# Seven raw weight places become places of high parts, and both splitting engines run further ahead

## The chip, the cores and the metric

The program runs on the 8 cores of one Trainium2 chip. Each core works on its own 64 tokens of the prompt and 8 tokens of the sample requests (72 rows), and reads every weight matrix from HBM itself; the cores do not exchange anything. The time of an execution is that of its slowest core, in microseconds (us). The engines are PE (TensorE), DVE (VectorE), ACT (ScalarE), POOL (GpSimd) and SP (SyncE, which here issues the weight transfers). TensorE's granted clock is given as a share of its full 2.4 GHz.

## The reference

One layer of a hybrid decoder in fp32: a norm, one input projection whose columns feed a short gated convolution and an mLSTM with a matrix memory, a norm for each group, the output projection, a second norm and a SwiGLU feed-forward network (2048 wide, 5632 hidden).

```python
xn = rmsnorm(x, n1g)
bg, cg, xt, q, k, v, o, ig, fg = split(xn @ w_in)
u = cg * xt
conv = sum(pad(u)[:, j:j + S] * conv_w[j] for j in range(3))
y_conv = rmsnorm(bg * conv, conv_g)
h, C1, n1, m1 = mlstm_chunked(q, k, v, ig + b_i, log_sigmoid(fg + b_f), C0, n0, m0)
# inside: num / max(abs(den), exp(-m)) for every token
y_ml = sigmoid(o) * rmsnorm(h, ml_g)
x = x + concat([y_conv, y_ml]) @ w_out
hn = rmsnorm(x, n2g)
x = x + (silu(hn @ wg) * (hn @ wu)) @ wd
```

The outputs are y for prompt and sample and the new states of the convolution and of the memory.

## The kernel before

**Pieces.** The weights come in 392 pieces of 128 x 1024 fp32 (512 KB), numbered in the order of STREAM. Pieces 0 to 39 are five chunks interleaved: k, and with it q, c0, x0 and b0 (the keys of all 512 tokens, the queries, and the first half of the convolution's three factors). Pieces 40 to 47 are c1, 48 to 55 x1 and 56 to 63 b1, the second half of the convolution. 64 to 95 are v0, v1, o0 and o1 (values and output gates). 96 to 127 are the output projection: its four column blocks out0 to out3, four pieces each for the convolution's half of the rows (96 to 111), then four each for the mLSTM's half (112 to 127). From 128 on come g0 (128 to 135), u0 (136 to 143), and so on through the gate and up matrices, and last the 88 pieces of w_down. SLOT_OF[chunk, j] is the number of a chunk's piece j, LAST[chunk] that of its last one.

**A piece's way.** SP loads it into a raw place (L401). ACT copies it, rounded to the fp32r format, into a place of high parts (`whi`, L874). DVE subtracts this from the raw piece and writes the low part `wlo` over the raw data (L1173). PE multiplies: high by high (L481), high weights by low activations (L482), low weights by high activations (L483). After the last of these the raw place and the high place are free.

**Places.** SBUF is laid out so that dead buffers turn into places of pieces. A table (L304 to L320) has for each stretch of memory how many of its pieces are high places, from which piece on they may be taken (`key`), what has to be done by then (`told`), and the piece until which they may be used. `deal` gives each piece the place that comes free earliest, and notes for SP (raw places) and ACT (high places) what to wait for. SP issues the pieces strictly in order (`load_weights`, L395 to L401): one late place holds up all that follow. It waits for PE through a counter of pieces, and at the end of some chunks for a bank of results.

**How far ahead.** ACT and DVE each run one list of instructions, in the order in which it is written. `ahead(n)` (L870 for ACT, L1168 for DVE) stands in these lists between the other work and splits all pieces up to n that have not been split. Its argument thus sets how many pieces are split before a given other step. Before the change most of them name a piece that is one to four ahead of the piece that PE needs when the step comes (`LOOK` is 4).

**Steps beside the pieces that the change touches.** After the keys ACT copies the transposed results (L982 to L987), takes a root (L993), and DVE makes the gates (`g_u`, L1356). In x1 DVE computes the masks' exponents and masked scores, and the taps of the convolution behind them. After b1, PE mixes the tokens' values (`mixx`, L456, in steps of two banks); ACT and DVE split the result (`ymhi` L1036, `ymlo` L1472, `mixed_low`). DVE computes the denominators in a chain of nine small operations, each waiting for the one before it (L1456 to L1465). In the first half of the output, DVE and ACT take turns in a norm of each head (squares, root, gate), then DVE updates the sample's memory in four steps (`memory8`, L1546), each followed by a wait for its end and the release of its bank, then copies `th` (the transposed heads, from PE L816) into `mixf` (L1554) and makes its low part. In the second half `second_norm` does the norm after the residual.

## Time and profile before

| | before |
|---|---|
| median of 3 runs | 769.36 us (768.43 to 769.5) |
| profiled execution, its own time | 769.85 us |
| its span on core 1, the slowest | 768.2 us (cores 759.2 to 768.2) |
| granted clock, core 1 | 0.973 |
| busy: PE, DVE, ACT | 700.5, 563.6, 477.2 us |
| moved | 215.59 MB, mean 281 GB/s |

The profile is of one execution, on core 1. Busy times are shares of the whole span, in which several stages with different limits follow each other. So the table of stages is read first (busy time of each engine, clock, share of the DMA engines and their rate in each stretch of time), then what an engine waited for in a stretch: a name in square brackets behind a group of instructions is the engine and line whose end let the group start, with the idle time ahead of it.

### The profile page before, as it was taken

What the parts mean: (1) busy time and instruction counts of PE and PEld (TensorE: products, weight loads), DVE (VectorE), ACT (ScalarE), POOL (GpSimd) and SP (SyncE); (2) the same over time, 40 slices, a digit from 0 to 9 for tenths busy, and PEclk for the clock granted to TensorE, in tenths of its full rate; (3) what the DMA queues carried; (4) which work ended last, traced back from release to release, by engine and by line L of the source; (5) the groups of instructions that cost most, each with busy time, mean ns of one, the idle gap of its engine ahead of it and who ended that gap; (6) DMA issues with size and microseconds to landing.
All of it is one profiled execution on the core that took longest, in us unless ns stands there. A gap on an engine that the chain in (4) does not pass through costs nothing.

```text
span 768.2 us, 11810 instructions; the slowest of 8 cores (759.2 to 768.2 us)
## 1 busy us (share of the span) xinstructions
PE 700.5 (91%) x3198; PEld 452.9 (59%) x3198; DVE 563.6 (73%) x671; ACT 477.2 (62%) x557; POOL 32.9 (4%) x81
## 2 busy tenths in 40 slices
PE   2999999889889998697899999999999969999985
PEld 2777677546578884453566666666655535665553
DVE  2664556677656677687699999988878849878775
ACT  3544645564235658266687877777667648766663
POOL 0008000000011210000000000000000000000000
PEclk9999999999899999899899999999999989999999
DMA  8999564264975799699699999999999999999991
GB/s 245 321 334 309 175 207 142 75 199 159 329 252 163 263 305 352 237 279 310 213 324 322 326 343 324 335 335 329 337 321 340 325 336 334 327 335 326 339 330 65
DMA packets 62405, 215.59 MB, mean 281 GB/s; under 512 B 6868, under 2 KB 9172, under 8 KB 62196
## 3 DMA queue, kind: packets, MB, share of 16 engines
q1 hardware_dynamic: 61180, 212.64, 84.4%
q10 hardware_dynamic: 1162, 2.19, 0.8%
q8 instruction: 29, 0.48, 0.2%
q14 instruction: 34, 0.28, 0.2%
HBM read 213.61 MB, written 1.20 MB: 280 GB/s over the span
## 4 chain that ended last, share of the span: by engine, by line
PE 61%; DMA 14%; SPq 8%; DVE 6%; issue 5%; ACT 4%; ACTq 0%; DVEq 0%
PE ps L481 14%; PE ps L483 14%; PE ps L482 14%; DMA raw<-w_down 8%; SPq L401 8%; DMA raw<-w_ffn 5%; PE ps L456 4%; ACT whi L874 3%; DVE wlo L1173 3%; PE ps L539 3%; PE ps L541 3%; PE ps L540 3%; DMA raw<-w_mix 2%; PE ps L745 1%; PE ps L747 1%
## 5 line engine op out<-in xcount | busy, mean ns | idle before, releaser
L1173 DVE TENSOR_TENSOR wlo<-raw,whi 128x1024 fp32r<-128x1024 f32 x392 | 462.2, 1223 | 116.6 <-ACT whi L874 107.2
L874 ACT ACTIVATE whi<-raw 128x1024 fp32r<-128x1024 f32 x392 | 401.5, 1056 | 120.9 <-PE ps L483 32.9
L481 PE MATMUL ps<-whi,xn2hi 128*72 128x512 f32 x352 | 140.3, 399 | 8.4 <-DVE wlo L1173 8.2
L483 PE MATMUL ps<-wlo,xn2hi 128*72 128x512 f32 x352 | 139.7, 397 | 0.0
L482 PE MATMUL ps<-whi,xn2lo 128*72 128x512 f32 x352 | 139.5, 396 | 0.0
L481 PE MATMUL ps<-whi,hhi 128*72 128x512 f32 x176 | 72.2, 410 | 11.1 <-DVE wlo L1173 11.0
L481 PEld LDWEIGHTS ps<-whi,xn2hi 128*72 128x72 f32 x352 | 50.2, 143 | 44.6 <-issue 15.9
L482 PE MATMUL ps<-whi,hlo 128*72 128x512 f32 x176 | 71.4, 406 | 0.0
L483 PE MATMUL ps<-wlo,hhi 128*72 128x512 f32 x176 | 71.3, 405 | 0.0
L483 PEld LDWEIGHTS ps<-wlo,xn2hi 128*72 128x72 f32 x352 | 50.3, 143 | 32.0 <-issue 0.9
L481 PE MATMUL ps<-whi,xohi 128*72 128x512 f32 (+1 forms) x144 | 59.4, 412 | 10.3 <-DVE wlo L1173 10.3
L482 PEld LDWEIGHTS ps<-whi,xn2lo 128*72 128x72 f32 x352 | 50.2, 143 | 29.2 <-issue 0.8
L482 PE MATMUL ps<-whi,xolo 128*72 128x512 f32 (+1 forms) x144 | 57.6, 400 | 0.0
L483 PE MATMUL ps<-wlo,xohi 128*72 128x512 f32 (+1 forms) x144 | 57.6, 400 | 0.0
L481 PEld LDWEIGHTS ps<-whi,hhi 128*72 128x72 f32 x176 | 25.8, 146 | 32.6 <-issue 18.9
L481 PE MATMUL ps<-whi,mixhi 128*72 128x512 f32 x64 | 27.0, 422 | 11.9 <-DVE wlo L1173 11.9
L483 PEld LDWEIGHTS ps<-wlo,hhi 128*72 128x72 f32 x176 | 25.8, 146 | 16.9 <-issue 2.1
L481 PEld LDWEIGHTS ps<-whi,xohi 128*72 128x72 f32 (+1 forms) x144 | 20.9, 145 | 23.7 <-issue 14.2
L482 PEld LDWEIGHTS ps<-whi,hlo 128*72 128x72 f32 x176 | 26.0, 148 | 15.0 <-issue 1.7
L539 PE MATMUL ps<-xThi,whi 128*128 128x512 f32 x64 | 26.9, 420 | 2.3 <-DVE wlo L1173 2.3
L483 PEld LDWEIGHTS ps<-wlo,xohi 128*72 128x72 f32 (+1 forms) x144 | 20.9, 145 | 13.4 <-issue 0.9
L456 PE MATMUL ps<-sm,xr 128*128 128x256 f32 x128 | 28.8, 379 | 0.0
(320 smaller groups left out, 695.8 us busy)
## 6 DMA issues: line engine op xcount, KB each, us to landing
raw<-w_ffn SPq DMA_DIRECT2D x176, 512.0 KB, 18.1
raw<-w_down SPq DMA_DIRECT2D x88, 512.0 KB, 19.1
raw<-w_mix SPq DMA_DIRECT2D x48, 512.0 KB, 9.5
raw<-w_conv SPq DMA_DIRECT2D x48, 512.0 KB, 5.4
raw<-w_out SPq DMA_DIRECT2D x32, 512.0 KB, 10.5
xr<-x_slots SPq DMA_DIRECT2D x4, 1024.0 KB, 15.7
vraw<-w_kvg SPq DMA_DIRECT2D x4, 272.0 KB, 15.9
xo<-x_own SPq DMA_DIRECT2D x1, 576.0 KB
```

What stands on the lines that cost most here:

```text
L401: sp.dma_start(raws[at_of[n]][:].rearrange("p k c -> p (k c)"), arrays[chunk][j]).then_inc(w_in[n % FLIGHT], 16)
L456: mm = lambda out, w, x, k, n: pe.matmul(out, w, x, start=k == 0, stop=k == n - 1)
L481: pe.matmul(out, hi(k), whi[:, kk, c], start=k == 0, stop=False)
L482: pe.matmul(out, lo(k), whi[:, kk, c], start=False, stop=False)
L483: ins = pe.matmul(out, hi(k), wlo[:, kk, c], start=False, stop=k == last)
L539: pe.matmul(out, hi, xhi, start=k == 0, stop=False)
L540: pe.matmul(out, hi, xlo, start=False, stop=False)
L541: return pe.matmul(out, lo, xhi, start=False, stop=last)
L745: pe.matmul(out, hi, whi[:, kk, c], start=False, stop=False)
L747: ins = pe.matmul(out, hi, wlo[:, kk, c], start=False, stop=False)
L874: act.activation(hi_of[piece][:], raws[at_of[piece]][:], ACT.Copy).then_inc(hi_ok, 1)
L1173: tt(los[j][:], raws[j][:], hi_of[piece][:].bitcast(F32), ALU.subtract).then_inc(lo_ok, 1)
```

## The change

**Places.** In four rows of the table, seven raw places become high places: one of S0 to S1 (used until x1), two of D0 to D1 (until c1), two of the three of D0 to D2 (from v0 on until out3; free after four mixed parts instead of two; after out3 all three are raw places again), and two of A0 to W0 (until the values begin to end). The raw ring has 13 places instead of 16 in the keys, and 10 from their end until x1; 17 high places exist instead of 10, 7 of them from the start instead of 4. By the deal, the piece that takes the place of piece 111 is number 134; before, it is 136. Then 135 to 140 take places that are free after `th`. From piece 160 on each piece follows the one 25 back in both versions.

**How far ahead.** The arguments of `ahead` change on ACT and DVE, by one to four pieces, from the keys to the end of the output. In the second half of the output DVE has split 4 and ACT 6 pieces past a column block before the residual work of that block, 3 and 3 before.

**Order.** The first `mixed_low` now stands before the denominators, the second behind them. The four updates of the memory stand in a row, with one wait for all and then the four releases. The copies of `th` stand behind pieces 108 and 109.

```diff
-                (S0, S1, 0, -R1, [], LAST["x1"]),
-                (D0, D1, 0, -R1, [], LAST["c1"]),
+                (S0, S1, 1, -HI, [], LAST["x1"]),
+                (D0, D1, 2, -HI, [], LAST["c1"]),
...
-                (D0, D2, 0, SLOT_OF["v0", 0], [("mixed", 2)], always),
+                (D0, D2, 2, SLOT_OF["v0", 0], [("mixed", 4)], LAST["out3"]),
...
-                (A0, W0, 0, LAST["x1"], [("wide", WIDE_AT["score", ST // 2 - 1] + 1)], SLOT_OF["v0", 3] - 1),
+                (A0, W0, 2, LAST["x1"], [("wide", WIDE_AT["score", ST // 2 - 1] + 1)], SLOT_OF["v0", 3] - 1),
...
+                (D0, D2, 0, LAST["out3"], [("use", USE["out3"] + 1)], always)):
...
             for j in range(PIECES):
                 first = SLOT_OF["k", j]
-                ahead(first + 1)
+                ahead(first + 4)
...
-            ahead(LAST["b1"] + LOOK)
+            ahead(LAST["b1"] + 1)
...
+            mixed_low(0)
+            ahead(LAST["b1"] + 2)
             src, free = use("den")
...
-            mixed_low(0)
             for j in range(1, PIECES):
                 here = SLOT_OF["v0", j]
+                ahead(here - 3)
                 mixed_low(j)
-                ahead(here)
+                ahead(here + 1)
...
-            for i, h in enumerate(HEADS8):
-                src, free = wide_use("memory8", h)
+            for h in HEADS8:
+                src, _ = wide_use("memory8", h)
                 stt(state[:, h, :], state[:, h, :], floor8[:, h, 2 * TS - 1:2 * TS], src[:, 0:DV + 1], ALU.mult,
                     ALU.add).then_inc(memory8_ok, 1)
-                dve.wait_ge(memory8_ok, i + 1)
+            dve.wait_ge(memory8_ok, H)
+            for free in wide_free:
                 dve.sem_inc(free, 1)
-            ahead(SLOT_OF["out2", 3])
+            ahead(SLOT_OF["out3", 1])
...
             for n in range(CH):
                 if n:
-                    ahead(LAST[f"out{n}"] + 1)
-                    second_norm(n - 1, LAST[f"out{n}"] + 2)
-                ahead(LAST[f"out{n}"] + 3)
+                    ahead(LAST[f"out{n}"] + 2)
+                    second_norm(n - 1, LAST[f"out{n}"] + 3)
+                ahead(LAST[f"out{n}"] + 4)
```

Three places show how rows move; `whi` and `wlo` are a piece's two parts, and the numbers behind them are those of places. On ACT at the end of the keys, first before and then after:

```order
L906 ACTIVATE junk,ss<-xr 128x1024 x4
L874 ACTIVATE whi_170<-raw_200 128x1024
L874 ACTIVATE whi_171<-raw_202 128x1024
L874 ACTIVATE whi_172<-raw_204 128x1024
L982 ACTIVATE valsT<-ps 128x512
L984 ACTIVATE keys_56<-ps 16x512
L987 ACTIVATE keysT<-ps 128x512 x2
L874 ACTIVATE whi_206<-raw_176 128x1024
L993 ACTIVATE rr<-ms 128x8
L874 ACTIVATE whi_207<-raw_178 128x1024
L938 ACTIVATE bt<-ps,ro 72x512
```

```order
L907 ACTIVATE junk,ss<-xr 128x1024 x4
L875 ACTIVATE whi_196<-raw_192 128x1024
L875 ACTIVATE whi_171<-raw_174 128x1024
L875 ACTIVATE whi_172<-raw_176 128x1024
L875 ACTIVATE whi_173<-raw_178 128x1024
L984 ACTIVATE valsT<-ps 128x512
L986 ACTIVATE keys_56<-ps 16x512
L989 ACTIVATE keysT<-ps 128x512 x2
L994 ACTIVATE rr<-ms 128x8
L875 ACTIVATE whi_203<-raw_180 128x1024
L875 ACTIVATE whi_204<-raw_182 128x1024
L939 ACTIVATE bt<-ps,ro 72x512
```

One piece more is split after the last squares and before the copies of the keys, and none is left between those copies and the root `rr`.

On DVE behind b1, at the denominators (`dmin` to `fl8c`) and the first two mixed low parts (`ymlo`), before and after:

```order
L1173 TENSOR_TENSOR wlo_223<-raw_222,whi_170 128x1024
L1173 TENSOR_TENSOR wlo_225<-raw_224,whi_171 128x1024
L1456 TENSOR_TENSOR dmin<-ps,consts_s 64x256
...
L1465 TENSOR_REDUCE fl8c<-pick_168 8x4
L1472 SCALAR_TENSOR_TENSOR ymlo<-ps,vecs_s,ymhi 128x4x64 x4
L1173 TENSOR_TENSOR wlo_227<-raw_226,whi_172 128x1024
```

```order
L1171 TENSOR_TENSOR wlo_185<-raw_184,whi_172 128x1024
L1452 SCALAR_TENSOR_TENSOR ymlo<-ps,vecs_s,ymhi 128x4x64 x2
L1171 TENSOR_TENSOR wlo_218<-raw_217,whi_173 128x1024
L1466 TENSOR_TENSOR dmin<-ps,consts_s 64x256
...
L1475 TENSOR_REDUCE fl8c<-pick_168 8x4
L1452 SCALAR_TENSOR_TENSOR ymlo<-ps,vecs_s,ymhi 128x4x64 x2
L1171 TENSOR_TENSOR wlo_220<-raw_219,whi_203 128x1024
```

The first mixed step and piece 65 now stand ahead of the nine operations, the second mixed step and piece 66 behind them.

On DVE in the first half of the output, from the memory's updates (`state_s`) past the copies of `th` (`mixf`), before and after:

```order
L1173 TENSOR_TENSOR wlo_219<-raw_218,whi_244 128x1024
L1546 SCALAR_TENSOR_TENSOR state_s<-state_s,floor_108,ps 128x257 x4
L1173 TENSOR_TENSOR wlo_235<-raw_234,whi_245 128x1024
L1173 TENSOR_TENSOR wlo_183<-raw_182,whi_206 128x1024
L1173 TENSOR_TENSOR wlo_209<-raw_208,whi_207 128x1024
L1173 TENSOR_TENSOR wlo_211<-raw_210,whi_173 128x1024
L1554 TENSOR_TENSOR mixf<-ps,vecs_s 128x288 x2
L1173 TENSOR_TENSOR wlo_213<-raw_212,whi_170 128x1024
L1479 TENSOR_TENSOR mixlo<-mixf,mixhi 128x288 x2
L1173 TENSOR_TENSOR wlo_185<-raw_184,whi_171 128x1024
```

```order
L1171 TENSOR_TENSOR wlo_185<-raw_184,whi_241 128x1024
L1542 SCALAR_TENSOR_TENSOR state_s<-state_s,floor_108,ps 128x257 x4
L1171 TENSOR_TENSOR wlo_187<-raw_186,whi_242 128x1024
L1171 TENSOR_TENSOR wlo_189<-raw_188,whi_204 128x1024
L1171 TENSOR_TENSOR wlo_191<-raw_190,whi_170 128x1024
L1171 TENSOR_TENSOR wlo_193<-raw_192,whi_237 128x1024
L1171 TENSOR_TENSOR wlo_230<-raw_229,whi_238 128x1024
L1171 TENSOR_TENSOR wlo_240<-raw_239,whi_171 128x1024
L1551 TENSOR_TENSOR mixf<-ps,vecs_s 128x288 x2
L1459 TENSOR_TENSOR mixlo<-mixf,mixhi 128x288 x2
L1171 TENSOR_TENSOR wlo_232<-raw_231,whi_205 128x1024
```

The number of pieces between the updates and the copies goes from four to six, and the piece that stood between copies and low parts is now ahead of both.

## Rows read from the trace of the kernel before

**Rows 1.** Stages of core 1: stretch, length, busy (count), clock, DMA share, GB/s

```profile
139.00:168.00 29.00, 22.81 (x105) 13.24 (x104) 22.73 (x50) 19.79 (x25) 0.00 (x0) 1.00 0.46 136
168.00:207.00 39.00, 34.50 (x180) 21.50 (x179) 28.57 (x67) 14.04 (x18) 0.00 (x0) 0.91 0.72 233
207.00:223.00 16.00, 13.70 (x67) 11.92 (x67) 8.88 (x17) 6.27 (x9) 3.23 (x16) 0.89 0.72 257
223.00:289.00 66.00, 66.00 (x392) 54.54 (x391) 44.54 (x56) 38.58 (x49) 11.57 (x48) 1.00 0.78 253
289.00:331.00 42.00, 32.52 (x131) 19.30 (x130) 29.03 (x40) 25.76 (x43) 0.00 (x0) 0.92 0.83 278
331.00:378.00 47.00, 38.87 (x162) 22.29 (x161) 32.45 (x40) 25.77 (x35) 0.00 (x0) 0.93 0.86 277
378.00:754.00 376.00, 361.09 (x1556) 217.08 (x1555) 320.24 (x292) 275.21 (x284) 0.00 (x0) 0.98 0.99 327
```

**Rows 2.** SP's waits, 139 to 331 us: total us, times, longest

```profile
SPq L397 <- PE ps L483: 106.4, 46, 16.4
SPq L397 <- PE ps L456: 22.7, 4, 8.6
```

**Rows 3.** SP's issues around 331 us: start, us, line, what

```profile
308.24 21.64 SPq L401 DMA_DIRECT2D raw<-w_ffn  x8
330.94 0.33 SPq L401 DMA_DIRECT2D raw<-w_ffn  x1
```

**Rows 4.** Page part 2: PE's busy tenths in 40 slices of 19.2 us

```profile
PE   2999999889889998697899999999999969999985
```

**Rows 5.** Page part 6: DMA issues of w_conv, us to landing

```profile
raw<-w_conv SPq DMA_DIRECT2D x48, 512.0 KB, 5.4
```

**Rows 6.** PE in 139 to 168 us: start, busy, [idle ahead, releaser]

```profile
143.91 0.43 PE L481 MATMUL ps<-whi,xohi 128*72 128x512 f32 x1 [0.62 <-DVE wlo L1173]
147.17 0.42 PE L481 MATMUL ps<-whi,xohi 128*74 128x512 f32 x1 [1.34 <-DVE wlo L1173]
161.36 0.43 PE L481 MATMUL ps<-whi,xohi 128*74 128x512 f32 x1 [2.24 <-DVE wlo L1173]
```

**Rows 7.** Page part 5: the two splitting lines, mean ns, idle ahead

```profile
L1173 DVE TENSOR_TENSOR wlo<-raw,whi 128x1024 fp32r<-128x1024 f32 x392 | 462.2, 1223 | 116.6 <-ACT whi L874 107.2
L874 ACT ACTIVATE whi<-raw 128x1024 fp32r<-128x1024 f32 x392 | 401.5, 1056 | 120.9 <-PE ps L483 32.9
```

**Rows 8.** DVE in 139 to 168 us, around piece 45

```profile
159.99 3.50 DVE L1173 TENSOR_TENSOR wlo<-raw,whi 128x1024 fp32r<-128x1024 f32 x3 [0.27 <-DVE yc L1279]
```

**Rows 9.** PE in 207 to 224 us: mixed steps, first value, piece 66

```profile
208.78 7.07 PE L456 MATMUL ps<-sm,xr 128*128 128x256 f32 x32
...
218.16 0.59 PE L738 MATMUL ps<-whi,nothing 128*72 128x512 f32 x1 [2.31 <-ACT whi L874]
...
223.02 0.40 PE L481 MATMUL ps<-whi,xohi 128*72 128x512 f32 x1
```

**Rows 10.** DVE in 207 to 223 us: first of the chain, mixed low parts

```profile
213.27 0.41 DVE L1456 TENSOR_TENSOR dmin<-ps,consts_s 64x256 f32<-64x256 f32 x1
...
216.82 0.88 DVE L1472 SCALAR_TENSOR_TENSOR ymlo<-ps,vecs_s,ymhi 128x256 fp32r<-128x256 f32 x2 [0.24 <-ACT ymhi L1036]
```

**Rows 11.** DVE in 289 to 331 us: one memory update, pieces 104 to 107, 108

```profile
309.41 0.48 DVE L1546 SCALAR_TENSOR_TENSOR state_s<-state_s,floor,ps 128x257 f32<-128x257 f32 x1 [0.27 <-DVE state_s L1546]
...
311.65 4.63 DVE L1173 TENSOR_TENSOR wlo<-raw,whi 128x1024 fp32r<-128x1024 f32 x4 [0.27 <-DVE state_s L1546]
...
322.13 1.23 DVE L1173 TENSOR_TENSOR wlo<-raw,whi 128x1024 fp32r<-128x1024 f32 x1 [0.27 <-DVE mixf L1554]
```

**Rows 12.** PE in 289 to 331 us: pieces 104 and 108, th

```profile
313.02 0.43 PE L481 MATMUL ps<-whi,mixhi 128*72 128x512 f32 x1 [3.16 <-DVE wlo L1173]
...
320.17 0.67 PE L816 MATMUL ps<-consts_s,hb 72*128 72x72 f32 x8
...
323.51 0.43 PE L481 MATMUL ps<-whi,mixhi 128*72 128x512 f32 x1 [2.67 <-DVE wlo L1173]
```

More of the change, by code:

```diff
@@ L954, in _ @@
                 first = SLOT_OF["k", j]
-                ahead(first + 1)
+                ahead(first + 4)
                 if j and j % 2 == 0:
                     key_chunk_end(WITH_KEYS[j * GROUP - 1][0])
-                ahead(first + 3)
                 if j == PIECES - 1:
@@ L962, in _ @@
                     values_high(2 * j + 2)
+                ahead(first + (6 if j else 4))
                 turned_high(2 * j + 2)
-                ahead(first + 4)
+                ahead(first + (7 if j else 5))
                 turned_high(2 * j + 3)
-                ahead(first + 5)
+                ahead(first + 7)
                 if j == 0:
@@ L980, in _ @@
                         square(ST + t, t, 1)
+            ahead(LAST["k"] + 6)
             src, free = use("V")
@@ L1009, in _ @@
             act.sem_inc(free, 1)
-            ahead(LAST["c1"] + LOOK)
+            ahead(LAST["c1"] + 5)
             conv_gate(1)
@@ L1054, in _ @@
                 mixed_high(j)
-                ahead(here)
+                ahead(here + 2)
                 if j == 1:
@@ L1065, in _ @@
                     mix_high(0, 0, NG)
-                ahead(here + 3)
-            ahead(LAST["v1"] + 2)
+                ahead(here + 5)
+            ahead(SLOT_OF["out0", 2])
             for i in range(2):
@@ L1113, in _ @@
                 if n:
-                    ahead(LAST[f"out{n}"] + 2)
+                    ahead(LAST[f"out{n}"] + 4)
                     x1_high(n - 1)
-                ahead(LAST[f"out{n}"] + 3)
+                ahead(LAST[f"out{n}"] + 6)
                 act.wait_ge(x1_ok, n + 1)
@@ L1284, in _ @@
                 first = SLOT_OF["k", j]
-                ahead(first + 1)
+                ahead(first + 3)
                 if j == 6:
                     conv_in(0)
-                ahead(first + 3)
+                ahead(first + 4)
                 if j == PIECES - 1:
@@ L1292, in _ @@
                     values_low(2 * j + 2)
+                ahead(first + (6 if j else 4))
                 turned_low(2 * j + 2)
-                ahead(first + 4)
+                ahead(first + (7 if j else 5))
                 turned_low(2 * j + 3)
-                ahead(first + 5)
+                ahead(first + 7)
                 if j == 0:
@@ L1317, in _ @@
                     conv_taps(0)
+            ahead(LAST["k"] + 6)
             dve.wait_ge(use_ready, USE["GK"] + 1)
@@ L1327, in _ @@
                 dve.sem_inc(free, 1)
-            ahead(first + 4)
             dve.wait_ge(sq_ok, 2 * ST)
@@ L1376, in _ @@
             conv_out(0)
-            ahead(SLOT_OF["c1", PIECES - 1])
+            ahead(LAST["c1"])
             src, free = use("tk")
@@ L1381, in _ @@
             dve.sem_inc(free, 1)
-            ahead(SLOT_OF["x1", LOOK + 1])
+            ahead(SLOT_OF["x1", 5])
             src, free = use("arow")
@@ L1445, in _ @@
             conv_in(1)
-            ahead(LAST["x1"] + LOOK)
+            ahead(LAST["x1"] + 4)
             conv_taps(1)
@@ L1449, in _, with mixed_low, mix_low @@
             dve.tensor_copy(tail[:, :, HALO:2 * HALO], u[:, :, UW - HALO:UW]).then_inc(tail_ok, 1)
-            ahead(LAST["b1"] + LOOK)
+            ahead(LAST["b1"] + 1)
+            def mixed_low(j):
+                src, free = wide_use("mixx", j)
+                dve.wait_ge(mixx_act, 2 * j + 2)
+                for k in range(2 * j, 2 * j + 2):
+                    x = src[:, (k % 2) * H * TL:(k % 2 + 1) * H * TL].rearrange("p (h t) -> p h t", t=TL)
+                    stt(ymlo[:, k % YK, :, 0:TL], x, V["g1"][:, k:k + 1], ymhi[:, k % YK, :, 0:TL].bitcast(F32), ALU.mult,
+                        ALU.subtract).then_inc(mixx_dve, 1)
+                dve.wait_ge(mixx_dve, 2 * j + 2)
+                dve.sem_inc(free, 1)
+            def mix_low(i, k0, k1):
+                dve.wait_ge(mixhi_ok, i + 1)
+                tt(mixlo[:, k0:k1, :], mixf[:, k0:k1, :], mixhi[:, k0:k1, :].bitcast(F32), ALU.subtract).then_inc(mixlo_ok, 1)
+            mixed_low(0)
+            ahead(LAST["b1"] + 2)
             src, free = use("den")
@@ L1465, in _ @@
             link(dve.tensor_reduce(fl8c[S8], pick8[S8], AX.X, ALU.add))
-            def mixed_low(j):
-                src, free = wide_use("mixx", j)
-                dve.wait_ge(mixx_act, 2 * j + 2)
-                for k in range(2 * j, 2 * j + 2):
-                    x = src[:, (k % 2) * H * TL:(k % 2 + 1) * H * TL].rearrange("p (h t) -> p h t", t=TL)
-                    stt(ymlo[:, k % YK, :, 0:TL], x, V["g1"][:, k:k + 1], ymhi[:, k % YK, :, 0:TL].bitcast(F32), ALU.mult,
-                        ALU.subtract).then_inc(mixx_dve, 1)
-                dve.wait_ge(mixx_dve, 2 * j + 2)
-                dve.sem_inc(free, 1)
-            def mix_low(i, k0, k1):
-                dve.wait_ge(mixhi_ok, i + 1)
-                tt(mixlo[:, k0:k1, :], mixf[:, k0:k1, :], mixhi[:, k0:k1, :].bitcast(F32), ALU.subtract).then_inc(mixlo_ok, 1)
-            mixed_low(0)
             for j in range(1, PIECES):
                 here = SLOT_OF["v0", j]
+                ahead(here - 3)
                 mixed_low(j)
-                ahead(here)
+                ahead(here + 1)
                 if j == 1:
@@ L1513, in _ @@
                     dve.memset(vaug[:, :, DV:DV + 1], 1.0)
-                ahead(here + 3)
-            ahead(LAST["v1"] + 2)
+                ahead(here + 5)
+            ahead(SLOT_OF["out0", 2])
             for i in range(2):
```

43 lines of the change are left out of this document (19 added, 24 removed).

## The prediction, made before the changed kernel had run

> **What bounds the kernel now.** I read the table of stages first, then SP's waits, then PE's waits stage by stage with what DVE and ACT do in them. Pieces have numbers in the order of the stream: k 0 is piece 0, c1 is 40 to 47, x1 48 to 55, b1 56 to 63, the values and output gates 64 to 95, the output projection 96 to 127, g0 128 to 135, u0 136 to 143.
>
> The table has two halves. From 378 us the DMA engines are busy to 0.99 and move 327 GB/s until the last weights have landed at 754 us [rows 1]: a piece of 0.524 MB takes 1.60 us, and nothing on PE, DVE or ACT shortens that half. Before it the DMA share is 0.46 to 0.86, and what holds the transfers back is SP: of the 192 us from 139 to 331, it waits 106.4 for matmuls of L483 and 22.7 for those of L456 to free a raw place [rows 2]. So up to 378 the order of cause is ACT and DVE split a piece, PE uses it, its place comes free, the next transfer starts. PE itself is idle for 6.2 us in 139 to 168, 4.5 in 168 to 207, 2.3 in 207 to 223, none in 223 to 289, 9.5 in 289 to 331 and 8.1 in 331 to 378 [rows 1], nearly always until DVE's low part (L1173) is there, as rows further on show. The end is therefore a start plus a fixed length: the start is when PE is through with the piece from which on transfers never pause again.
>
> Dealing out the places as the program does gives that piece. Before, piece 136 goes into the place of piece 111; it is issued at 330.94, the ninth transfer of w_ffn after the eight from 308.24 on [rows 3]. I call this moment T. Changed, the piece that waits for 111 is 134, since the ring is two places shorter there. Pieces 135 to 140 then go into places that th frees, all at once; from piece 160 on both versions wait for the same earlier piece, 25 back.
>
> **The change, part by part.** The profiled run took 769.85 us with a span of 768.2; that is 0.49 above the median of 769.36. I subtract from 769.85 and then take off 0.5.
>
> *Keys (to 139 us).* ACT and DVE split two to four pieces sooner, into three more high places; the raw ring goes from 16 to 13. PE is busy for nine tenths or more of the slices 2 to 7, up to 134 us [rows 4], and the 13 pieces left are as many as the kernel has lived with since c1 began, against landings of 5.4 us [rows 5]. Nothing moves: 0, with the token loads, which SP reaches three pieces later and still ahead of their keys.
>
> *End of the keys and c1 (139 to 168).* Pieces 39 to 41 are split before the keys end, so the waits of 0.62 and 1.34 us [rows 6] go: 2.0. With them the chain behind them (the transposes, the exponential, g_u) comes about 2.3 earlier. But DVE now has pieces 43 and 44 behind that chain instead of 44 alone: one more low part of 1.22 us [rows 7] before piece 45, which PE awaits longest (2.24 us, [rows 6]). 45 starts at 159.99 [rows 8], then at 159.99 - 2.3 + 1.2 = 158.9: gain 1.1. Bounds: a loss of 1.2 if only the added piece counts, a gain of 6.2 if all idle time of the stage went.
>
> *x1 and b1 (168 to 207).* DVE does the masked scores before piece 56 instead of behind it, and the same work up to the convolution. PE waits a little before 56 instead of before 57. The long wait before piece 60 stays, since the taps still stand ahead of it. 0.
>
> *Denominators (207 to 223).* Both mixed steps for PE end at 208.78 + 7.07 = 215.85, and PE starts the values at 218.16, after 2.31 of idle time [rows 9]; the profile names ACT, but DVE's chain of nine small steps from 213.27 to 216.82 and the mixed low parts behind it end at the same time [rows 10]. Now the first mixed step comes first and values can start at 215.85: 2.3 earlier. The chain of 3.55 us then stands before piece 66. DVE: mixed to 214.5, piece 65 to 215.8, chain to 219.3, second mixed step (1.2 with its waits) to 220.5, piece 66 to 221.7. PE took 66 at 223.02 [rows 9]; so of 2.3 about 1.3 is left, and a new idle time of some 2 us may cost clock. I take 0.7, bounds -0.5 and 2.3. Further on, 66 of 66 us are PE's [rows 1], so nothing can be gained there; the later release of a place (after four mixed parts instead of two) delays SP by a few us where the transfers have time.
>
> *First half of the output (289 to 331).* Three edits. (a) Pieces 98 and 99 are split before the sample values are read: one low part of 1.22 on DVE and two high parts of 1.06 on ACT [rows 7] leave the chain of squares, root and gate that ends in piece 103. The two engines alternate in it, so I take 1.9, bounds 1.2 and 3.3. (b) Each of the four updates of state takes 0.48 behind a wait of 0.27 for the one before [rows 11]; without the three waits 0.8 goes, and piece 104, behind them, is what PE waits 3.16 for [rows 12]. (c) Pieces 108 and 109 are split ahead of th's copies, not at 322.13 behind them [rows 11]. PE's 2.67 before 323.51 [rows 12] shrinks to about 0.7 before piece 110, as DVE still copies and splits mixf: 2.0. Sum 4.7. The banks of the state updates now come free together; the next user, th, is 7 us away (313.02 to 320.17, [rows 12]), so that costs nothing, and ACT's small stores to HBM, moved behind two more pieces, have no one behind them that PE awaits.
>
> Clock: PE ran at 0.92 of its full 2.4 GHz in this stage [rows 1], 42 x 0.08 = 3.4 us lost, right behind the waits that shrink. Half of it: 1.6, bounds 0 and 3.4.
>
> Together T comes 1.1 + 0.7 + 4.7 + 1.6 = 8.1 us earlier.
>
> *After T.* Between 331 and 378 the transfers ran at 277 instead of 327 GB/s: 47 x (1 - 277/327) = 7.2 us lost [rows 1], since places came too late. With ACT 6 and DVE 4 pieces ahead in the second half, and the places of th falling to pieces 135 to 140, they no longer come late by my count (PE has three us in hand at the tightest, piece 150). The two pieces more that are still to move cost 2 x 1.60 = 3.2. Net 4.0, bounds 0 (waits as before) and 7.2. All that PE gains here beyond that, up to 8 us of idle time, is lost: it meets the DMA limit sooner.
>
> Sum: 8.1 + 4.0 = 12.1. 769.85 - 12.1 - 0.5 = **757.3 us**, by this case's scatter 753 to 761.
>
> **Rivals.** *The order on DVE, not the depth, makes PE wait.* DVE is busy 22.7 of 29 and 29 of 42 us in the two stages with most idle time [rows 1]; if its chains only trade places, nothing is gained in c1 and at the denominators, half of 4.7 in the output, no clock: 2.4 + 4.0 = 6.4, **763 us**. For it speaks that each wait is for L1173; against it that ACT's high parts are idle-ended waits there too, which depth does cure. 0.22.
>
> *The transfers hide it all.* If the landings between 331 and 378 were limited by HBM, not by places, a shorter wait of PE would be taken back before 378: about **769 us**. Against it: SP waits for PE through all of that time [rows 2, 3]. 0.06. The Trainium skill's Perfetto Trace Analysis, Identifying the Most-Contended Engine, says that the engine with the highest utilization is the one to optimize first; taken over the whole span that is the DMA, and by that rule a change that gives raw places away gains nothing. The table of stages disagrees: before 378 the DMA share is at most 0.86.
>
> *All lost clock comes back.* PE's granted clock was 0.91, 0.89 and 0.92 in the three stages with long waits: 39 x 0.09 + 16 x 0.11 + 3.4 = 8.7 us [rows 1], of which 1.6 are counted. With the other 7.1: **750 us**. Against it: the wait of 3 us before piece 60 stays. 0.10. The Trainium skill's TensorE: Matmul & The Clock Gate, What's actually happening, says that the array's clock is throttled by default and released by recent activity; the rows agree in that the clock falls only in stages with idle time.
>
> *Slower: the raw ring is too short in c1 to b1.* It holds 10 pieces there, down from 13. PE takes six matmuls a piece, each 361.09 / 1556 = 0.232 us [rows 1], so 1.4: 14 us from release to use. Splitting 5 to 7 pieces ahead leaves 4 to 7 us for a landing of 5.4 [rows 5], so ACT could stand in its row at a transfer with a root, an exponential or a gate behind it. It decides from 0.5 us for each of the 24 pieces (12 us); at 0.65 us the time would be **773 us**. Against it: PE's waits themselves give the transfers time, and the DMA share is only 0.46 there [rows 1]. 0.05.
>
> **How the numbers follow.** Forecast 0.57, the rivals as given. The range of 750 to 764 takes in the forecast with its bounds, the first rival and the edge of the third. Faster by over 0.2% (the least that a measurement of this kernel tells from no change): 0.57 + 0.22 + 0.10 = 0.89, put at 0.88; within it 0.06; slower 0.06.
>
> **What would show it.** PE is through with piece 111, and SP issues the piece behind it, at about 322 to 324 us instead of 330.9; no wait over 1 us stands before 108. The DMA share is over 0.95 from there on. A wait of about 2 us stands before piece 66, none before the values. PE's wait before 60 is still about 3 us. I am wrong if SP's issues still pause after T, if ACT waits for landings before 200 us, or if PE waits in 223 to 289.

## The result, and the profile after it

The changed kernel takes 760.14 us against 769.43 (medians); the ratio is 0.9874, 95% interval 0.9857 to 0.9892, so 9.3 us are gained (8 to 11). Forecast were 757.3 us in a range of 750 to 764, that is 12.1 us less than before. The sign and the range held; of the terms of the sum some did not. In some executions, up to 833 us, some cores ran at a lower granted clock; ratios and means over runs leave these out.

The profiled execution has a span of 758.5 us on core 0, the slowest this time. The stages again, columns as in [rows 1]:

```profile
139.00:168.00 29.00, 24.97 (x109) 14.31 (x108) 20.38 (x46) 18.98 (x23) 0.00 (x0) 0.88 0.76 238
168.00:207.00 39.00, 34.54 (x181) 23.02 (x179) 25.54 (x64) 14.65 (x18) 0.00 (x0) 0.91 0.70 221
207.00:223.00 16.00, 13.43 (x69) 10.66 (x68) 10.80 (x21) 4.09 (x7) 2.52 (x16) 0.89 0.88 269
223.00:289.00 66.00, 66.00 (x391) 54.77 (x390) 46.24 (x56) 40.95 (x55) 13.59 (x48) 1.00 0.81 254
289.00:331.00 42.00, 37.17 (x160) 22.33 (x159) 32.94 (x44) 27.61 (x43) 0.00 (x0) 0.96 0.94 296
331.00:378.00 47.00, 44.53 (x199) 26.66 (x198) 41.62 (x48) 38.22 (x47) 0.00 (x0) 1.00 1.00 333
378.00:754.00 376.00, 350.32 (x1497) 208.11 (x1495) 309.13 (x284) 258.70 (x269) 0.00 (x0) 0.98 0.96 318
```

The reader is to see two things against [rows 1]. The stages 289 to 331 and 331 to 378 have changed most: the DMA share went from 0.83 and 0.86 to 0.94 and 1.00, and PE's idle time from 9.5 and 8.1 us to 4.8 and 2.5. PE's part of the first three has hardly changed: in 139 to 168 it is idle for 4.0 us instead of 6.2, but its clock is now 0.88 of full there, where it was 1.00. The DMA share of 139 to 168 went from 0.46 to 0.76: more pieces are now loaded in this stage and fewer ahead of it.

PE's waits of the changed kernel (start, busy, in brackets the idle time ahead) in c1, at the values and in the first half of the output:

```profile
152.61 0.68 PE L482 MATMUL ps<-whi,xohi 128*74 128x512 f32 x1 [3.72 <-DVE wlo L1171]
...
218.47 0.67 PE L482 MATMUL ps<-whi,xohi 128*72 128x512 f32 x1 [2.58 <-DVE wlo L1171]
...
301.21 0.43 PE L482 MATMUL ps<-whi,mixhi 128*72 128x512 f32 x1 [1.47 <-DVE wlo L1171]
307.04 0.55 PE L482 MATMUL ps<-whi,mixhi 128*72 128x512 f32 x1 [2.51 <-DVE wlo L1171]
318.27 0.42 PE L482 MATMUL ps<-whi,mixhi 128*72 128x512 f32 x1 [0.63 <-DVE wlo L1171]
```

In c1 the three waits of 0.62, 1.34 and 2.24 us [rows 6], and two that these rows leave out (0.49 before piece 42, 1.14 before 44), became one of 3.72 before piece 43 and one of 0.32 before 45, and the 0.68 us of the matmul behind the first of them, against 0.42, are the slow clock that it brought. At the values the wait of 2.31 ahead of the first value [rows 9] became one of 2.58 ahead of piece 66. In the output the 3.16 before piece 104 became 2.51, the 2.67 before 108 is gone, and 0.63 is left before 110 [rows 12].

SP's issues of pieces 126 and 127 in the changed kernel, with the last long pause ahead of T between them (start, length):

```profile
302.92 0.33 SPq L402 DMA_DIRECT2D raw<-w_out  x1
...
309.85 0.33 SPq L402 DMA_DIRECT2D raw<-w_out  x1
```

and the time from issue to landing of the pieces issued from 320 to 322 us, those around the one that waits for piece 111; below it the same of the kernel before for the piece at 330.94:

```profile
raw<-w_ffn SPq DMA_DIRECT2D x3, 512.0 KB, 9.5
```

```profile
raw<-w_ffn SPq DMA_DIRECT2D x1, 512.0 KB, 6.2
```

Before, the piece behind T met a short queue and landed 6.2 us later; now it lands 9.5 us later. On the mean of the eight cores the piece issued at T lands 6.0 us later before and 9.0 after (9.5 in the second run). These 3 us or somewhat more are the main thing that the prediction did not have.

Since the profiled cores differ from run to run, the table below is made from all eight cores of each trace, as means, and counted from the time at which PE ends piece 0 (on the mean 26.8 to 27.8 us into the span, which only says how a run began). T is the end of PE's last matmul on piece 111. From piece 160 on, both versions wait for the same earlier pieces, and from its landing to that of the last piece it takes 371.1 us before and 370.6 after. In c1 to c4 it is 370 to 372 us, in e1 to e4 about 375 and in d1 to d4 375 to 378, each group on another chip; so below landings are compared, and times only as ratios to the kernel before on the same chip.

| kernel | T | piece 135 landed | piece 160 landed |
|---|---|---|---|
| before | 300.3 | 304.7 | 351.1 |
| changed | 293.7 | 304.6 | 344.9 |
| changed, again (c1) | 293.1 | 304.1 | 344.0 |
| c2: before + first half of output | 293.2 | 300.8 | 344.3 |
| c3: before + second half of output | 300.2 | 304.7 | 345.1 |
| d4: before + both halves | 294.2 | 302.4 | 343.5 |
| d1: c3 + new places | 299.4 | 307.7 | 348.8 |
| e1: changed, stores last | 292.5 | 300.6 | 340.7 |
| e2: changed, old second half | 292.9 | 304.1 | 345.3 |
| e3: changed, 66 and 67 earlier | 289.6 | 300.9 | 342.2 |
| e4: changed, gates' gaps used | 288.4 | 299.7 | 341.1 |
| d3: e3 and e4 together | 285.1 | 296.2 | 337.8 |
| c4: e1, e3 and e4 together | 285.0 | 292.9 | 332.7 |

T came 6.6 us earlier (7.2 in the second run). Yet piece 135 landed only 0.1 earlier (0.6), and piece 160 6.2 (7.1). So the gain of T was taken back before 135 landed, and what was gained in the end appeared between 135 and 160. The experiments were made to find out where the first went and where the second came from.

### The profile page after: what moved, and what is told of

Same layout as the page of the kernel before. It is cut to its first block, busy times and chain, and to the rows that moved or that the text cites. A ratio compares the mean times of both kernels' runs of the same rounds, so it can differ in the third digit from the quotient of the medians.

```text
span 758.5 us, 11807 instructions; the slowest of 8 cores (750.6 to 758.5 us)
## 1 busy us (share of the span) xinstructions
PE 697.4 (92%) x3198; PEld 450.3 (59%) x3198; DVE 564.6 (74%) x671; ACT 476.7 (63%) x557; POOL 35.2 (5%) x81
## 4 chain that ended last, share of the span: by engine, by line
PE 52%; SPq 20%; DMA 14%; DVE 5%; issue 5%; ACT 2%; ACTq 0%; DVEq 0%
SPq L402 19%; PE ps L482 11%; PE ps L483 11%; PE ps L484 11%; DMA raw<-w_down 8%; DMA raw<-w_ffn 5%; PE ps L457 4%; PE ps L540 3%; PE ps L541 3%; PE ps L542 2%; DVE wlo L1171 2%; DMA raw<-w_mix 2%; ACT whi L875 1%; PE ps L746 1%; PE ps L748 1%
```

## The experiments

Theory A is that in the changed kernel the transfers flow without a pause from about 310 us, so that everything moved after that, the stores too, lengthens the end. Theory B is the prediction's: the end hangs on T, and what lies beside T costs nothing. The kernel before took 773.7 beside e1 to e4, 769.1 beside c1 to c4 and 774.2 beside d1 to d4, so ratios to it are what compares.

**e1, the stores of states at the end.** ACT's five stores (the states of the memory, its maxima and the convolution's tail) go behind the last piece that ACT splits.

```diff
-            act.dma_start(m_d, rows[4:5, TL - 1:TL]).then_inc(stored, 16)
...
-            act.dma_start(memory8_d, state[:]).then_inc(stored, 16)
...
             for n in range(CH):
                 ahead(LAST[f"down{n}"] + AHEAD)
+                if n == CH - 1:
+                    act.wait_ge(rows_ok, 1)
+                    act.dma_start(m_d, rows[4:5, TL - 1:TL]).then_inc(stored, 16)
...
+                    act.dma_start(memory8_d, state[:]).then_inc(stored, 16)
```

> The changed kernel with ACT's five stores of states to HBM (0.58 MB, some of it in packets of a few bytes) issued after the last piece is split, not at 316 to 319 us. Theory A (in the changed kernel the transfers flow without a pause from about 310 us, where SP issues piece 127, so everything moved after that lengthens the end; the stores fall into this stretch, and pieces 127 to 133 land 2.6 us apart instead of 1.6): 3 to 5.5 us less than the changed kernel's 760.1, ratio to before 0.980 to 0.984. Theory A with the landings slowed by other cores and not by the stores: only their bytes, 0.58 MB / 327 GB/s = 1.8 us less, ratio 0.985. Theory B (as in the prediction, the end hangs on the moment T at which PE is through with piece 111): the stores are ahead of it or beside it, 760.1, ratio 0.987.

Ratio 0.9844 (0.9824 to 0.9864), against 0.9874 for the changed kernel: 2.3 us better. That is between theory A's first range (up to 0.984) and the 0.985 for the stores' bytes alone, and the intervals overlap, so the time does not choose. In the table pieces 135 and 160 land 3.3 to 4.2 us earlier than in the two runs of the changed kernel, and T hardly moves (0.6 to 1.2).

**e2, the old run-ahead in the second half of the output,** in the changed kernel.

```diff
-                    ahead(LAST[f"out{n}"] + 4)
+                    ahead(LAST[f"out{n}"] + 2)
                     x1_high(n - 1)
-                ahead(LAST[f"out{n}"] + 6)
+                ahead(LAST[f"out{n}"] + 3)
...
-                    ahead(LAST[f"out{n}"] + 2)
-                    second_norm(n - 1, LAST[f"out{n}"] + 3)
-                ahead(LAST[f"out{n}"] + 4)
+                    ahead(LAST[f"out{n}"] + 1)
+                    second_norm(n - 1, LAST[f"out{n}"] + 2)
+                ahead(LAST[f"out{n}"] + 3)
```

> The changed kernel with the run-ahead numbers of before in the second half of the output (DVE 1 to 3 and ACT 2 to 3 pieces past a block, 4 in g0). Theory A (transfers never pause after 310 us, and 10 to 17 us of them are queued): PE's waits of some 8 us between 331 and 378 come back and cost 0 to 1 us, ratio to before 0.987 to 0.989. Theory B (the prediction: these waits make places come late and cost 4.0 net): 764, ratio 0.993.

Ratio 0.9902 (0.988 to 0.9923): 2.2 us worse than the changed kernel, between the two forecasts. The stage 331 to 378 of its slowest core, columns as in [rows 1]:

```profile
331.00:378.00 47.00, 38.77 (x167) 21.98 (x166) 34.95 (x41) 31.64 (x41) 0.00 (x0) 0.96 0.99 325
```

PE is idle for 8.2 us there, as before the change, and the DMA share is still 0.99: with T this early, PE's waits no longer hold up transfers. That is theory A's picture, and piece 160 lands only 0.4 to 1.3 us later; the time itself leaves both open.

**e3, pieces 66 and 67 ahead of the later steps of the denominators,** in the changed kernel.

```diff
             dve.sem_inc(free, 1)
+            ahead(LAST["b1"] + 4)
             tt(rden[0:TL], floor[0:TL], diagonal, ALU.mult)
```

> The changed kernel with pieces 66 and 67 split by DVE ahead of the eight later steps of the denominators, not behind them. PE's wait of 2.57 us before piece 66 and the slow clock behind it (3.4 us at half speed, 1.7 lost) go; the second mixed step comes 2.4 us later and may make PE wait before piece 68. Theory A (PE's path up to piece 104 sets when the pauses end): 2.5 to 4 us less than 760.1, ratio to before 0.982 to 0.984. Rival (the transfers set the time already at the values, or the wait only moves to piece 68): 760, ratio 0.987.

Ratio 0.9858 (0.9835 to 0.988), 1.2 us better than the changed kernel, whose 0.9874 lies inside the interval. The time lies between theory A's range and its rival's. On PE the edit did what was expected; the stage 207 to 223 of its slowest core:

```profile
207.00:223.00 16.00, 16.00 (x89) 13.53 (x88) 10.42 (x20) 3.57 (x6) 4.51 (x16) 1.00 0.87 255
```

All 16 us are PE's, at full clock, where the changed kernel has 13.43 at 0.89. Against the mean of the two runs of the changed kernel, T comes 3.8 us earlier and piece 160 lands 2.3 earlier.

**e4, pieces 42 to 47 in the gaps of the gates' chain,** in the changed kernel.

```diff
+            ahead(LAST["b0"] + 3)
             act.wait_ge(ms_ok, 1)
...
+            ahead(LAST["b0"] + 4)
             dve.wait_ge(r_ok, 1)
...
-            ahead(LAST["b0"] + 3)
+            ahead(LAST["b0"] + 5)
             src, free = use("tk0")
...
+            ahead(LAST["b0"] + 6)
             dve.wait_ge(e_ok, 1)
...
-            ahead(LAST["b0"] + 5)
+            ahead(LAST["b0"] + 8)
             dve.wait_ge(ln_ok, 1)
```

> The changed kernel with pieces 42 to 47 split by DVE in the places where it stands idle in the chain of the gates (42 and 43 before the root is awaited, 44 before the copy of keys, 45 before the exponential is awaited, 46 and 47 before the logarithm), and piece 42 by ACT before its root. Theory A: PE's wait of 3.72 us before piece 43 and the slow clock behind it (6.8 us at half speed, 3.4 lost) go, less a new wait of 1 to 3 us before piece 48: 3 to 5 us less than 760.1, ratio to before 0.981 to 0.984. Rival (the order only moves the wait to the end of the chain, and the slow clock with it): 760, ratio 0.987.

Ratio 0.9853 (0.983 to 0.9876), 1.6 us better than the changed kernel, whose 0.9874 again lies inside the interval. The only wait left in the stage is the one that was expected before piece 48, the first of x1:

```profile
160.04 0.43 PE L482 MATMUL ps<-whi,xohi 128*74 128x512 f32 x1 [1.78 <-DVE wlo L1172]
```

```profile
139.00:168.00 29.00, 27.22 (x139) 15.46 (x137) 22.45 (x50) 20.73 (x26) 0.00 (x0) 1.00 0.88 272
```

The wait of 3.72 us and the slow clock are gone; DVE does no less (22.45 us busy), it only does it in the time in which it stood still. T is 5.0 us earlier, piece 160 lands 3.4 earlier. e4's time, too, lies between the two forecasts: for e3 and e4 alone the times cannot tell theory A from its rivals.

**c1, the changed kernel again,** beside c2 to c4.

> The changed kernel once more, as the measure for the other three on this chip. Both theories: ratio to before 0.986 to 0.989.

Ratio 0.9865 (0.981 to 0.992), as both theories have it.

**c2, the edits of the first half of the output alone,** in the kernel before: the run-ahead numbers from the end of the values to piece 112, the updates of the memory in a row, pieces 108 and 109 ahead of the copies of th. ACT's stores move with them, from behind pieces 109 and 110 to behind 112 and 114.

```diff
-            ahead(LAST["v1"] + 2)
+            ahead(SLOT_OF["out0", 2])
...
-                dve.wait_ge(memory8_ok, i + 1)
+            dve.wait_ge(memory8_ok, H)
+            for free in wide_free:
                 dve.sem_inc(free, 1)
-            ahead(SLOT_OF["out2", 3])
+            ahead(SLOT_OF["out3", 1])
```

> The kernel before with the edits of the first half of the output alone (run-ahead numbers from the end of the values to piece 112, the four memory updates in a row, pieces 108 and 109 ahead of the copies of th); places and all else as before. The prediction's terms for this are 4.7 and 1.6 of clock. Theory A (in the kernel before, the pause that ends last is SP's at 367 to 376 us for PE's pieces 131 to 135, so PE's time at 111 carries through in full): PE through with 111 about 6 us earlier, time 5 to 6.5 us less, ratio 0.9915 to 0.9935. Rival (the edits need the seven high places; with ten, ACT finds no place to run ahead into): 0 to 2 us, ratio 0.9975 to 1.

Ratio 0.9897 (0.9859 to 0.9936), 762.35 us: 6.8 to 7.9 gained, somewhat more than theory A's range, which the interval takes in. T is 7.1 us earlier, all of the change's, without the seven high places: the rival falls. Piece 135 lands only 3.9 earlier.

**c3, the run-ahead numbers of the second half alone,** in the kernel before (the lines of e2, the other way round).

> The kernel before with the run-ahead numbers of the second half of the output alone (DVE 2 to 4, ACT 4 to 6 pieces past a block). Theory A: PE's waits of 1.2, 1.2, 2.4 and 1.9 us and the slow clock in 331 to 378 go, and with them SP's pauses at 350 and 367 to 376; from 331 on the transfers flow: 4 to 6 us less, ratio 0.992 to 0.995; c2 and c3 together would be 9 to 12, more than the 9.3 of the whole change, as the transfers become the bound. Prediction: the net 4.0 without the two pieces' 3.2, so up to 7.2 less, ratio 0.9906.

Ratio 0.9882 (0.9836 to 0.9927), 760.93 us: 8 to 9 us gained with T as before, more than either forecast, though the interval takes in the prediction's 0.9906; piece 160 lands 6.0 earlier. c2 and c3 each bring nearly what the whole change brings. Their stages 331 to 378, first c2, then c3:

```profile
331.00:378.00 47.00, 37.04 (x160) 21.16 (x159) 33.59 (x40) 30.00 (x39) 0.00 (x0) 0.96 0.91 288
```

```profile
331.00:378.00 47.00, 44.90 (x205) 27.39 (x204) 41.58 (x48) 36.10 (x46) 0.00 (x0) 1.00 1.01 330
```

In c2 the pauses after T are still there (0.91), only earlier; in c3 they are gone.

**d1, c3 with the new table of places.** The edits of the table from the change's diff (four rows changed, one added), in the kernel of c3.

> The kernel before with the run-ahead numbers of the second half of the output (as c3) and with the changed table of places, nothing else; PE's way up to piece 111 as before. Theory A, with its books: behind the moment T at which PE is through with piece 111 the transfers flow, so the two pieces more that are then still to move cost 2 x 1.6 = 3.2 against c3: 764 where c3 gave 760.9, ratio to before 0.992 to 0.993. Rival (the two places cost nothing, as queued transfers cover them): as c3, ratio 0.988.

Ratio 0.9963 (0.9946 to 0.998), where c3 had 0.9882: the places cost 6 us by the ratios, at least 1.5 by the nearer ends of their intervals, and the interval lies above theory A's 0.992 to 0.993. In the table T is 0.8 earlier than in c3, and still piece 135 lands 3.0 later and piece 160 3.7. By the landings theory A's price of two pieces, 3.2, is borne out, if T's 0.8 is left aside; the rival falls.

**d2, the stores last in the kernel before** (the edit of e1).

> The kernel before with ACT's five stores of states issued after the last piece is split. Theory A: before, the stores fall into a pause of SP that PE sets (132 has landed at 324.9, 133 is issued at 325.98), so they cost nothing there: ratio 0.998 to 1.002. Rival (the stores cost their 2 to 3.4 us wherever they stand ahead of the end): ratio 0.9955 to 0.9975.

Ratio 1.0001 (0.9984 to 1.0018). Before the change the stores cost nothing.

**d4, both halves of the output on the old places,** c2 and c3 together.

> The kernel before with the edits of both halves of the output (c2 and c3 together), on the old table of places and with the old order up to the values. Theory A by its books: T is 7 us earlier than in c3, two pieces fewer are to move after it than in the changed kernel, and the stores now meet flowing transfers (3.4): 760.9 - 7.0 + 3.4 = 757.3, some 2.5 us less than the changed kernel, ratio to before 0.983 to 0.986. Rival (c2 and c3 each take nearly the whole gain because HBM, shared by eight cores, bounds them at about 760): ratio 0.987 to 0.989.

Ratio 0.9869 (0.9846 to 0.9891): no better than the changed kernel, and between theory A's range and its rival's. The trace tells them apart: against c3, T is 6.0 us earlier, and pieces 135 and 160 land only 2.3 and 1.6 earlier. Something takes 3.7 to 4.4 us back, with the places as in c3. That fits the stores, which meet flowing transfers here and a pause in c3. The rival, a bound of about 760 us by HBM, falls with c4's 747.87.

**c4 and d3, all three edits together, and the same without the one on the stores.**

> The changed kernel with the three edits together: the stores of states at the end, pieces 66 and 67 ahead of the later steps of the denominators, pieces 42 to 47 in the gaps of the gates' chain. Each alone gave 1 to 2.5 us where PE gained 3 to 5. Theory A (PE's time up to the last pause before piece 104 carries through, and the transfers from then on are the bound): PE reaches 111 about 7 us earlier than in the changed kernel; 4 to 6 us less than it, ratio to before 0.979 to 0.982. Rival (the transfers, sharing HBM with the other cores, are the bound earlier than piece 104, so PE's gains are mostly taken back): 2 to 3 us, ratio 0.983 to 0.985.

> The three edits of c4 without the one on the stores: the stores are again issued at the end of the output's first half. Theory A (the stores lengthen a stretch without pauses; pieces 127 to 134 land 2.46 us apart instead of 1.97): 3.4 us more than c4's 747.9, ratio to before 0.975 to 0.977. Rival 1 (only their bytes count, 1.8 us): 0.9735 to 0.9745. Rival 2 (they cost nothing, and the gain of c4 over the single edits is PE's): 0.9715.

c4: 747.87 us, ratio 0.9715 (0.9676 to 0.9754), the fastest kernel of the case and some 6 us below theory A's range, which had gone by the single times. d3: 0.9789 (0.9769 to 0.9809), above the range that was forecast for it from c4, so the stores weigh more than was put. The stores alone are worth 5.7 us of the difference by the ratios, at least 1.1 by the nearer ends of the intervals; by the landings of 135 and 160 they are worth 3.3 and 5.1. The two kernels ran on different chips, and d1 and c3, which do not differ in stores, already differ by 0.7 between 135 and 160; the 3.3 is the safer figure. Rival 2 falls, and rival 1 by the landings. The two differ in one edit, and the slowest core of the runs is core 2 in both, so one stretch can be laid side by side: 308 to 323 us, columns as in [rows 1], first d3, then c4.

```profile
308.00:323.00 15.00, 14.36 (x66) 8.67 (x65) 14.63 (x15) 11.99 (x15) 0.00 (x0) 1.00 1.01 267
```

```profile
308.00:323.00 15.00, 14.36 (x66) 8.75 (x65) 14.73 (x15) 11.54 (x14) 0.00 (x0) 1.00 0.95 292
```

And the DMA queues in it (packets, MB, share of the 16 engines; q1 is SP's, q10 ACT's), again first d3, then c4, which has no row of q10:

```profile
q1 hardware_dynamic: 925, 3.38, 84.9%
q10 hardware_dynamic: 442, 0.61, 16.2%
```

```profile
q1 hardware_dynamic: 1200, 4.39, 95.3%
```

PE is busy for 14.36 us in both. With the stores the same 15 us bring 3.38 MB of weights, without them 4.39. The 1.01 MB between them are two pieces, 3.1 us at 327 GB/s, for 0.61 MB of stores.

## Why the prediction held, and where it did not

PE's times below are means of the eight cores, counted from its end of piece 0.

*Keys: 0.* PE was through with piece 30 after 93.8 us before and 93.7 after. It held, though pieces now land about 10 us later there (39 at 111.0 us of the span instead of 100.6).

*End of the keys and c1: 1.1.* PE gained 1.0 us by piece 47. The size was right by luck, as the mechanism was wrong: the step took the longest wait to stay at piece 45, a low part later. In fact the order put 43 behind the chain of the gates, PE met the whole wait there, and the clock fell behind it, to 0.88 in the stage: 29 x 0.12 = 3.5 us. DVE itself stood idle in this time for want of ACT's exponential, with nothing of a piece in its list before it:

```profile
149.02 0.18 DVE L1354 TENSOR_SCALAR g_u<-g_e 128x20 f32<-128x20 f32 x1 [2.13 <-ACT g_e L1003]
```

e4, which fills this gap, shows what was to be had: PE is through with 47 after 130.1 us instead of 136.3.

*x1 and b1: 0.* PE lost 0.7 us between pieces 47 and 63. The wait before piece 60 stayed, as said (3.22 before, 3.21 after). But ACT now waits for landings at the end of b1, which the prediction had named as a sign of being wrong; on core 0, ahead of pieces 66 and 67:

```profile
192.97 1.06 ACT L875 ACTIVATE whi<-raw 128x1024 fp32r<-128x1024 f32 x1 [0.88 <-DMA raw<-w_mix]
194.77 1.06 ACT L875 ACTIVATE whi<-raw 128x1024 fp32r<-128x1024 f32 x1 [0.74 <-DMA raw<-w_mix]
```

Five of the eight cores have such waits at pieces 64 to 67, 1.4 to 3.4 us in all; the kernel before has none there. They cost PE nothing that the trace shows: it is through with piece 80 after 227.5 to 230.6 us on these cores and after 226.9 to 230.5 on the other three.

*Denominators: 0.7.* PE's lead grew by 3.2 us at the first value (2.3 were worked out) and fell by 3.7 by piece 80, behind the wait at 66: -0.5, the lower bound. The wait of some 2 us before 66 was foreseen, and that it "may cost clock"; the sum took less for it than it cost. The stage's clock is 0.89 with the wait of 2.58 us, and 1.00 in e3 without one. The Trainium skill's TensorE: Matmul & The Clock Gate, What's actually happening, ties the clock to how busy the array has been recently; these rows agree.

*First half of the output: 4.7, and 1.6 of clock.* From piece 95 to 111 PE gained 6.5 us where 6.3 were forecast: 2.1 in (a) by piece 103, 0.6 in (b) by 107, 3.8 in (c) with the clock. In (a) the waits of 1.29 and 0.90 us before pieces 99 and 100 went, and the chain that ends in 103 came as much earlier, so that the wait before 103 stayed at 1.5. c2 shows that these edits do it alone.

*T, 8.1 earlier.* Measured 6.6 to 7.2. What is missing are the terms of c1 and the denominators, 1.8 together, which with x1 and b1 came to about 0.

*After T: 7.2 won back, 3.2 for two pieces more, net 4.0.* Both terms hold alone, near their size. c3 has the first by itself and gained 8 to 9 us with T unchanged; between 135 and 160 the landings took 46.4 us before and take 40.4 in c3, 6.0 less. d1 has the second and lost 3.0 by piece 135 (3.8 counted from T).

With the measured terms, then, piece 135 should have landed 6.6 - 3.0 = 3.6 us earlier. It landed 0.1 earlier.

**The step that failed** is a sentence in edit (c): that ACT's small stores, moved behind two more pieces (three and four, by the edit), have no one behind them that PE awaits; the sum put them at nothing. No engine waits for them, and that was the wrong question: what matters is what else the DMA engines do. Before, they were issued from 322.18 us on, in a pause of SP that PE's wait made; now they are issued from 316.20 on. The rows of ACT's issues, first before, then after:

```profile
322.18 0.48 ACTq L1096 DMA_DIRECT2D m_prompt<-rows_s  x1
...
324.30 0.34 ACTq L1104 DMA_DIRECT2D memory<-state_s  x1
```

```profile
316.20 0.50 ACTq L1094 DMA_DIRECT2D m_prompt<-rows_s  x1
...
319.04 0.34 ACTq L1102 DMA_DIRECT2D memory<-state_s  x1
```

and the DMA share (last but one column) around them, first before, then after:

```profile
320.00:325.00 5.00, 2.33 (x15) 1.55 (x14) 3.78 (x6) 2.60 (x4) 0.00 (x0) 0.91 0.79 292
325.00:330.00 5.00, 5.00 (x18) 2.84 (x18) 4.84 (x6) 5.00 (x7) 0.00 (x0) 0.75 0.81 201
```

```profile
315.00:320.00 5.00, 4.37 (x20) 2.47 (x19) 4.47 (x7) 3.02 (x5) 0.00 (x0) 1.00 1.01 281
320.00:325.00 5.00, 5.00 (x23) 3.04 (x22) 5.00 (x6) 5.00 (x6) 0.00 (x0) 1.00 1.03 263
```

Before, the share is 0.8 and there is room; after, it is over 1.0 and the stores push weights out. So the change that took away the pause also took away the stores' cover. The stores cost nothing in the kernel before (d2, 1.0001) and some 3 to 4 us, by the landing of piece 135, once the pause is gone (e1, d3 against c4, d4 against c3). 6.6 - 3.0 - 3.3 = 0.3, near the 0.1 that piece 135 shows. All kernels sort by this one thing. The piece that SP issues at T (136 on the old places, 134 on the new) lands so long after T, in us, as means of the eight cores:

| stores | old places | new places |
|---|---|---|
| in the pause | before 6.0, c3 6.1 | d1 6.4 |
| at the end | d2 6.4 | e1 6.1, c4 6.1 |
| in the flow | c2 8.9, d4 9.4 | changed 9.0, c1 9.5, e2 9.5, e3 9.7, e4 9.8, d3 9.3 |

The stores in the flow add 3 us or somewhat more, on either table of places and on each chip; the places do not move this figure. The Trainium skill's DMA: Bandwidth & Descriptors, Issuing engines are not separate DMA queues, says that transfers end up on the same 16 DMA engines and interleave there, whichever engine starts them; d3 and c4 agree, with 4.39 MB of weights against 3.38 and 0.61 of stores.

So the sum by piece 160 is 0.3 + 6.0 = 6.3, measured 6.2 and 7.1. The medians, which go by the slowest core, gained 9.3. In the two profiled runs the mean of the cores gained 7.5 and the slowest 9.7, as the spread of the cores was narrower after the change (750.6 to 758.5, before 759.2 to 768.2). Over the runs beside and in c1 the mean of the cores gained 9.0 (763.7 to 754.7) and the slowest 10.1 (768.2 to 758.1). Some 2 us of the gain are thus not explained by the landings, and why the spread is narrower is not settled; in so far it is luck that the measured time lies nearer to the forecast than the terms do.

Of what was to show it, T came at 320.6 us of the span on the mean of the cores. The 322 to 324 that were said went by core 1, where it was 330.9 before; on the mean it was 327.9, so 8.1 less would have been 319.8. No wait over 1 us stands before 108. SP still waits for places after T, the other sign that was named for being wrong, but shorter; total us, times, longest, first before from 331 to 378, then after from 321.3 (T on core 0) to 378:

```profile
SPq L397 <- PE ps L483: 34.8, 17, 8.8
```

```profile
SPq L398 <- PE ps L484: 32.3, 24, 3.7
```

At 3.7 us the DMA engines still have pieces in hand: their share from 331 to 378 is 1.00. It is over 0.95 behind T, as said, but so it is from 315 us on, well ahead of T. That is the same error seen from SP: the flow no longer starts at T but at the end of the pause before piece 127, in the rows above.

*The rivals.* That the order on DVE and not the depth makes PE wait (763 us) was right in c1 and at the denominators and wrong in the output, where the clock came back too. That the transfers hide it all (769) fell: c2 shortens only PE's waits and gains 6.8 us or more. By the Trainium skill's Perfetto Trace Analysis, Identifying the Most-Contended Engine, taken over the whole span, the DMA would have been the one to optimize (281 GB/s before the change, by that page's 358 GB/s for a core an estimated 78%, against 73% for DVE, 62% for ACT and 59% for PE's weight loads); c4 loads the same pieces as the kernel before and takes 21 us less. That all lost clock comes back (750) fell: it rose from 0.92 to 0.96 in 289 to 331, stayed at 0.91 and 0.89 in 168 to 207 and 207 to 223, and fell from 1.00 to 0.88 in c1. That the raw ring is too short was right in that the places cost something (d1) and that ACT came to wait for landings at the end of b1, wrong in that these waits held PE up: what costs is two more pieces behind T.

*What stays open.* The times of e3 and e4 alone are 1.2 and 1.6 us better than the changed kernel's, each within its interval, while d3 with both is 6.5 us better (0.9874 - 0.9789 of 769); the landings of piece 160 are 2.3, 3.4 and 6.7 us earlier, which nearly adds up, so the single times are perhaps short by their scatter and not by a mechanism; that is not shown, as they were not repeated. T moved by 3.8, 5.0 and 8.3 in them; where the missing 1.6 us of each stay is not settled. c4's edits on the old places were not tried.

## What to carry to other kernels

A step that costs nothing may have a cover, and a change that removes idle time removes covers: ask of each transfer in a pause what it will meet once the pause is gone, also where no engine waits for it. Edits that remove the same idle time need not add up: here the first one that made the transfers flow moved the limit (c2 and c3 each brought nearly all of the gain), and from then on mainly bytes and the start of the flow counted. c4 moved that start once more, by PE's waits ahead of it, and took the stores out of the flow: 747.87 us. Where the engine that is waited for stands idle itself (DVE's 2.13 us in c1), look at the order of its list: e4 brought PE 6.2 us by it in c1, the change's deeper run-ahead 1.0.

## What the runs showed that was not expected

Stores of 0.61 MB pushed out 1.01 MB of weights in 15 us in which the DMA engines were busy to 1.01 with them (267 GB/s) and to 0.95 without (292 GB/s). By their packets' time they took 16.2% of the engines, 2.4 us; what the rest is, the runs don't show.
